# Zero products ahead of TensorE's first work, 128-row products for two sums, and attention steps moved to later chunks, in an eight-core FoX / differential attention / PEER layer

## The chip, the cores and the metric

One Trainium2 chip. The kernel runs as one program on 8 cores (two dies of four). Times are microseconds (us) of the slowest core; lower is better. Profiles are of the slowest core of one execution, core 2 here.

## What is computed

One encoder layer on 512 tokens of width 1024, float32 (DEPTH = 1), cut to what matters:

```python
n = rms_norm(h, mix_norm)
qf, kf, vf, f_logit, qd, kd, vd = split(n @ w_in)          # 8 FoX heads of 64, 8 differential heads of 2 x 32
kf = rms_norm(kf); qf = rms_norm(qf); kd, qd likewise by halves
C = cumsum(log_sigmoid(f_logit + b_f))                     # forget gate
fox  = softmax(qf @ kf.T / 8 + C[t] - C[s], causal) @ vf
diff = (softmax(qd1 @ kd1.T / s + bias) - lam * softmax(qd2 @ kd2.T / s + bias)) @ vd   # chunk causal
h = h + concat(fox, rms_norm(diff) * 0.8) @ w_out
q = rms_norm(h) @ w_query                                  # PEER: 8 heads, top 16 of 128 x 128 experts
h = h + sum_k(gelu(xb . expert_in[idx_k]) * g_k * expert_out[idx_k])
h = h + sigmoid(rms_norm(h) @ w_gate) * (p @ w_ple)
```

## The kernel before

Each core holds 64 query tokens and computes keys and values of all 512 tokens itself; no core talks to another. Engines run fixed programs that meet on semaphores, so the order written for an engine is the order it keeps, and a wait holds back all that stands behind it.

**Start.** Tokens and weight blocks arrive in chunks of 128 rows. ScalarE makes the rounded (fp32r) high part, VectorE or GpSimd the low part, and TensorE takes three products for each (high x high, low x high, high x low). `value_chunk(c)`, with 12 products, and `forget_chunk(c)`, with two (line 596), alternate for c = 0 to 7. The forget weights go through `w_f_parts`, zeroed by GpSimd, filled by ScalarE (line 1012) and VectorE (line 1227).

**Units.** Then TensorE walks through twelve units of 8 chunks with 3 products each (`wide_chunk`). This text counts them from 0 (`K_UNIT`): units 0 to 3 make the keys of the four FoX pairs of heads, units 4 to 7 those of the four differential pairs, units 8 to 11 (8 is `VD_UNIT`) the differential values. `after(u, c, step)` puts all other steps of TensorE behind chunk c of unit u:

- `queries`, then `key_means(0)`, behind chunk 7 of unit 0; `own_forget` behind (1, 2); `turn_queries` behind (1, 7).
- `key_means(n)` behind (n+1, 3): mean of squares of the keys, an eps row (line 655) and two products.
- `pair_scores(n)`: FoX at (n+2, 0), the first at (2, 2); differential at (n+2, 2). A FoX pair takes a product of queries and keys (line 672) and one that adds the forget rows (line 674), a differential pair four (lines 683, 685).
- `turn_weights(n)` at (n+2, 6), for the first FoX pair and the differential ones at (n+2, 7); `fox_values(n)` at (n+3, 0); `diff_values` in units 10 and 11.

A unit writes one of two PSUM banks, so chunk 0 of unit u waits until VectorE has normalized the keys of unit u-2:

```python
elif u - 2 < VD_UNIT:
    pe.wait_ge(k_ready, u - 2 - K_UNIT + 1)
```

`k_ready` is raised by `key_norm(n)` (line 1364), which needs `key_inverse(n)` of ScalarE. ScalarE's order for n is `key_squares(n)`, `weights(n-1)` (exponentials of the pair before), `high_part` of the weight blocks of `BLOCKS_BESIDE[n]` (two for n = 5 and 6, none for 7), `key_inverse(n)`, then for differential pairs `key_high_rows(n)`. VectorE's is `score_max(n-1)`, `weight_diag(n-1)`, `key_norm(n)`, `weights_out(n-1)`, `fox_out(n-1)`, `split_queries(n-1)`, `key_low_rows(n)`.

**After the units**: output projection, PEER queries and top-k, then 64 gathers of expert rows by GpSimd, which the DMA engines carry until some 380 us.

## Time and profile before

| | us |
|---|---|
| median of 3 runs (lowest to highest) | 397.42 (395.98 to 399.04) |
| the profiled execution, as timed | 396.5 |
| its span on the slowest core (2) | 394.3 |
| spans of the 8 cores | 388.2 to 394.3 |
| TensorE busy in the span | 266.8 (68%) |

The execution's time is its span and 2.2 us around it. "Busy" of TensorE is modelled from its issue times: a product of 512 columns shows as 0.39 us where the next one starts 0.23 us behind it, so distances between starts are the better measure.

### The profile page before, as it was taken

What the parts mean: (1) busy time and instruction counts of PE and PEld (TensorE: products, weight loads), DVE (VectorE), ACT (ScalarE), POOL (GpSimd) and SP (SyncE); (2) the same over time, 40 slices, a digit from 0 to 9 for tenths busy, and PEclk for the clock granted to TensorE, in tenths of its full rate; (3) what the DMA queues carried; (4) which work ended last, traced back from release to release, by engine and by line L of the source; (5) the groups of instructions that cost most, each with busy time, mean ns of one, the idle gap of its engine ahead of it and who ended that gap; (6) DMA issues with size and microseconds to landing.
All of it is one profiled execution on the core that took longest, in us unless ns stands there. A gap on an engine that the chain in (4) does not pass through costs nothing.

```text
span 394.3 us, 5016 instructions; the slowest of 8 cores (388.2 to 394.3 us)
## 1 busy us (share of the span) xinstructions
PE 266.8 (68%) x1876; PEld 147.6 (37%) x1876; DVE 219.0 (56%) x564; ACT 104.5 (26%) x229; POOL 122.5 (31%) x103
## 2 busy tenths in 40 slices
PE   2999987999999999988748276423434343333665
PEld 2788454666677677545521021000001000000222
DVE  2632887555746561138299985479455444444442
ACT  3661422534557410121141311112015000000023
POOL 3003334455365000005417444332434423540000
PEclk9999989999989899999955555555555555555869
DMA  7989998469210829599999999999999999999950
GB/s 208 311 261 261 311 291 265 115 192 242 101 55 0 245 86 315 204 305 346 321 333 347 342 338 347 338 344 328 322 334 342 343 340 342 343 334 340 338 189 29
DMA packets 20968, 105.97 MB, mean 269 GB/s; under 512 B 2968, under 2 KB 3512, under 8 KB 12368
## 3 DMA queue, kind: packets, MB, share of 16 engines
q0 software_dynamic: 9360, 67.11, 50.2%
q1 hardware_dynamic: 11584, 38.54, 32.0%
q8 instruction: 15, 0.25, 0.2%
q14 instruction: 9, 0.07, 0.1%
HBM read 105.37 MB, written 0.27 MB: 268 GB/s over the span
## 4 chain that ended last, share of the span: by engine, by line
PE 41%; DMA 36%; DVE 16%; issue 5%; ACT 1%; POOL 0%; SPq 0%; DVEq 0%; POOLq 0%
DMA turned_ring<-in_experts,idx 22%; DMA query_ring<-in_experts,idx 13%; PE banks L814 7%; PE banks L568 6%; PE banks L628 3%; PE banks L629 3%; PE banks L630 3%; PE banks L634 2%; PE banks L974 2%; PE banks L636 2%; PE banks L635 2%; PE banks L704 2%; DVE k_parts L1386 2%; DMA w_raw<-in_w_blocks 1%; PE banks L714 1%
## 5 line engine op out<-in xcount | busy, mean ns | idle before, releaser
L548 POOL DMA_INDIRECT first_ring<-in_experts,idx x30 | 37.4, 1246 | 96.4 <-DVE idx L1585 48.9
L974 PE MATMUL banks<-first_ring,spread 128*32 128x256 f32 x240 | 31.1, 610 | 44.8 <-DVE spread L1647 44.7
L1637 DVE CUSTOM_DVE_ANT_0 first_ring<-x_dup,first_ring 128x1024 f32<-128x1024 f32 x30 | 36.6, 1223 | 27.3 <-DMA first_ring<-in_experts,idx 27.1
L511 POOL TENSOR_TENSOR w_lo<-w_raw,w_hi 128x1024 fp32r<-128x1024 f32 x12 | 29.1, 2433 | 68.0 <-ACT w_hi L993 68.0
L1142 ACT ACTIVATE act_z<-z 128x1 f32<-128x1 f32 x64 | 13.0, 203 | 131.7 <-DVE z L1637 130.5
L974 PE MATMUL banks<-turned_ring,spread 128*32 128x256 f32 x192 | 25.0, 616 | 30.6 <-DVE spread L1647 30.0
L1637 DVE CUSTOM_DVE_ANT_0 turned_ring<-x_dup,turned_ring 128x1024 f32<-128x1024 f32 x24 | 29.4, 1225 | 27.6 <-DMA turned_ring<-in_experts,idx 27.6
L548 POOL DMA_INDIRECT turned_ring<-in_experts,idx x23 | 25.0, 1087 | 33.2 <-PE banks L974 24.5
L974 PEld LDWEIGHTS banks<-first_ring,spread 128*32 128x32 f32 x240 | 5.9, 137 | 68.5 <-DVE spread L1647 67.8
L974 PE MATMUL banks<-query_ring,spread 128*32 128x256 f32 x80 | 10.8, 634 | 25.8 <-DVE spread L1647 25.8
L628 PE MATMUL banks<-nT_hi,w_hi 128*128 128x512 f32 x64 | 28.0, 437 | 0.0
L629 PE MATMUL banks<-nT_lo,w_hi 128*128 128x512 f32 x64 | 26.2, 409 | 0.0
L630 PE MATMUL banks<-nT_hi,w_lo 128*128 128x512 f32 x64 | 26.2, 409 | 0.0
L974 PEld LDWEIGHTS banks<-turned_ring,spread 128*32 128x32 f32 x192 | 5.1, 140 | 50.2 <-DVE spread L1647 47.2
L1637 DVE CUSTOM_DVE_ANT_0 query_ring<-x_dup,query_ring 128x1024 f32<-128x1024 f32 x10 | 12.2, 1225 | 13.4 <-DMA query_ring<-in_experts,idx 13.1
L1647 DVE TENSOR_SCALAR spread<-con,act_z,g_all 128x32 f32<-128x32 f32 x64 | 19.1, 298 | 0.4 <-ACT act_z L1142 0.3
L1079 ACT ACTIVATE p_sb<-p_sb,small 128x512 f32<-128x512 f32 x12 | 8.7, 723 | 37.7 <-DVE small L1411 19.0
L993 ACT CAST w_hi<-w_raw 128x1024 fp32r<-128x1024 f32 x15 | 15.4, 1041 | 12.2 <-DMA w_raw<-in_w_blocks 12.1
L548 POOL DMA_INDIRECT query_ring<-in_experts,idx x10 | 9.4, 940 | 22.0 <-PE banks L974 21.1
L568 PE MATMUL banks<-w_hi,nT_hi 128*128 128x512 f32 x32 | 10.1, 427 | 7.2 <-ACT w_hi L998 7.2
L974 PEld LDWEIGHTS banks<-query_ring,spread 128*32 128x32 f32 x80 | 2.0, 139 | 34.6 <-DVE spread L1647 34.6
L1207 DVE TENSOR_SCALAR v_sb<-banks,small 128x512 f32<-128x512 f32 x8 | 5.8, 749 | 15.8 <-PE banks L636 11.5
(241 smaller groups left out, 546.4 us busy)
## 6 DMA issues: line engine op xcount, KB each, us to landing
w_raw<-in_w_blocks SPq DMA_DIRECT2D x15, 512.0 KB, 9.6
wq_sb<-in_w_q SPq DMA_DIRECT2D x4, 1024.0 KB, 11.9
w_o<-in_w_out SPq DMA_DIRECT2D x4, 1024.0 KB, 8.7
w_query_late<-in_w_query SPq DMA_DIRECT2D x2, 2048.0 KB, 13.1
x_sb<-in_x SPq DMA_DIRECT2D x4, 512.0 KB, 11.8
w_g_early<-in_w_gate SPq DMA_DIRECT2D x1, 2048.0 KB
x_raw<-in_x_t SPq DMA_DIRECT2D x3, 516.0 KB, 8.3
w_query<-in_w_query SPq DMA_DIRECT2D x1, 1536.0 KB, 8.7
```

The costliest lines, as they stand in the source:

```text
L511: nc.gpsimd.tensor_tensor(w_lo[:, s, :], w_raw[:, b % RAW_RING, :], w_hi[:, s, :].bitcast(F32), ALU.subtract).then_inc(lo_made, 1)
L548: nc.gpsimd.indirect_dma_start(out=gathered_rows(j, 0, 2 * D), out_offset=None, in_=experts, in_offset=bass.IndirectOffsetOnAxis(ap=idx[:, ...
L568: return nc.tensor.matmul(banks[:, VF_BANKS[i], :], tokens[:, c, i * P:(i + 1) * P], weight, start=first, stop=last)
L628: nc.tensor.matmul(own, hi, nT_hi[:, c, :], start=first, stop=False)
L629: nc.tensor.matmul(own, hi, nT_lo[:, c, :], start=False, stop=False)
L630: t = nc.tensor.matmul(own, lo, nT_hi[:, c, :], start=False, stop=last)
L814: t = nc.tensor.matmul(banks[quarter(r), bank, at_col:at_col + width], stationary(c), weight(c, r), start=(c == first), stop=(c == last))
L974: t = nc.tensor.matmul(banks[quarter(r), Y_BANKS[j // GROUP_PICKS], 0:QUARTER_D], spread[:, j % 2, :], gathered_rows(j, D + r * QUARTER_D, ...
L993: nc.scalar.copy(w_hi[:, slot(b), :], w_raw[:, b % RAW_RING, :]).then_inc(hi_made, 1)
L1142: nc.scalar.activation(act_z[:, j:j + 1], z[:, j:j + 1], ACT.Gelu).then_inc(act_ready, 1)
L1637: nc.vector.tensor_tensor_reduce(out=rows_in, in0=x_dup[j // GROUP_PICKS][:], in1=rows_in, scale=1.0, scalar=0.0, op0=ALU.mult, op1=ALU.ad ...
L1647: nc.vector.tensor_scalar(spread[:, j % 2, :], ident4, act_z[:, j:j + 1], g_all[:, j:j + 1], ALU.mult, ALU.mult).then_inc(spread_ready, 1)
```

## The change

- **Start.** TensorE first waits for `w_f_parts` to be zeroed and issues 12 products of it with itself (128 x 128 by 512) into a bank used later; ScalarE's write to `w_f_parts` waits for them (`warmed`).
- **Full products.** The eps row moves from rows 64 and 96 of `c_rows` to a tile `e_rows` of its own (zeroed by GpSimd, in the place of `hot_raw`), multiplied by `e_ones` (two rows of ones), 128 rows in place of 64; the forget rows are multiplied with all 128 rows of `head_hot` in place of 40.
- **Moved on TensorE.** `own_forget` to (1, 5), `turn_queries` to (2, 1); the first FoX pair: scores to (2, 5), turning to (3, 1), values to (3, 6); differential scores from (n+2, 2) to (n+2, 4), their turning from (n+2, 7) to (n+3, 1); `diff_values` 0 and 1 some chunks on.
- **VectorE**: `key_norm(1)` ahead of the first pair's weights; `key_low_rows(n)` ahead of `weights_out(n-1)`; one `fox_out` copy in place of four. **ScalarE**: `weights(0)` behind `key_inverse(1)`.
- **Loads**: the second half of the sub-keys (`load_keys(0)`) ahead of the second query weights, chunk 7 of the first query weights with the late ones.

```diff
+                pe.wait_ge(filled, 1)
+                for k in range(WARM_UP):          # 12
+                    t = nc.tensor.matmul(banks[:, ROW_BANK, :], w_f_parts[:, 0, :],
+                                         w_f_parts[:, 0:4, :].rearrange("p c n -> p (c n)"), start=True, stop=True)
+                t.then_inc(warmed, 1)
...
-                    nc.tensor.matmul(banks[:, MEAN_BANK, :], head_hot[OWN:P, 0, :], c_rows[OWN:P, :], start=True,
-                                     stop=False)
+                    nc.tensor.matmul(banks[:, MEAN_BANK, :], e_ones[:], e_rows[:], start=True, stop=False)
...
-                        nc.tensor.matmul(banks[:, S_BANKS[n % 2], :], head_hot[0:LOW_AT + HEADS, n, :],
-                                         c_rows[0:LOW_AT + HEADS, :], start=False, stop=True).then_inc(s_done, 1)
+                        nc.tensor.matmul(banks[:, S_BANKS[n % 2], :], head_hot[:, n, :], c_rows[:], start=False, stop=True).then_inc(s_done, 1)
...
-                after(K_UNIT + 1, 2, own_forget)
-                after(K_UNIT + 1, 7, turn_queries)
+                after(K_UNIT + 1, 5, own_forget)
+                after(K_UNIT + 2, 1, turn_queries)
...
-                    after(u + 2, (0 if n else 2) if n < PAIRS else SCORE_AT, pair_scores, n)     # SCORE_AT, TURN_AT = 2, 7
-                    after(u + 2, (6 if n else 7) if n < PAIRS else TURN_AT, turn_weights, n)
-                    if n < PAIRS:
+                    if n == 0:
+                        after(u + 2, 5, pair_scores, n)
+                        after(u + 3, 1, turn_weights, n)
+                        after(u + 3, 6, fox_values, n)
+                    elif n < PAIRS:
+                        after(u + 2, 0, pair_scores, n)
+                        after(u + 2, 6, turn_weights, n)
                         after(u + 3, 0, fox_values, n)
+                    else:
+                        after(u + 2, SCORE_AT, pair_scores, n)                                   # SCORE_AT, TURN_AT = 4, 1
+                        after(u + 3, TURN_AT, turn_weights, n)
-                after(VD_UNIT + 2, 0, diff_values, 0)
-                after(VD_UNIT + 2, 6, diff_values, 1)
+                after(VD_UNIT + 2, 5, diff_values, 0)
+                after(VD_UNIT + 3, 0, diff_values, 1)
...
+                key_norm(1)
+                pair_weights(0)                  # score_max and weight_diag of a pair
+                weights_out(0)
+                split_queries(0)
+                for n in range(2, 2 * PAIRS):
+                    pair_weights(n - 1)
+                    key_norm(n)
+                    if n >= PAIRS:
+                        key_low_rows(n)
+                    weights_out(n - 1)
+                    if n < PAIRS:
+                        split_queries(n - 1)
+                    if n == PAIRS + 1:
+                        fox_out()
+                value_out(TILES, VD_UNIT)
+                pair_weights(2 * PAIRS - 1)
+                value_out(TILES + 1, VD_UNIT + 1)
+                weights_out(2 * PAIRS - 1)
```

## Rows read from the trace of the kernel before

**Rows 1.** The page's 40 slices: granted TensorE clock and DMA share, in tenths.
```profile
PEclk9999989999989899999955555555555555555869
DMA  7989998469210829599999999999999999999950
```

**Rows 2.** Chain that ended last: start us, length us, what.
```profile
7.20 5.42 PE banks L568 x12
...
13.09 2.72 PE banks L568 x12
```

**Rows 3.** Timeline 0 to 45 us: start us, us, engine, line, operation.
```profile
11.39 0.22 DVE L1227 TENSOR_TENSOR w_f_parts<-w_f,w_f_parts 128x64 fp32r<-128x64 f32 x1
```

**Rows 4.** Timeline 35 to 52 us (idle before it and its releaser in brackets).
```profile
48.54 1.94 PE L644 MATMUL banks<-wq_sb,n_own 128*64 128x512 f32 x8 [0.29 <-DMA wq_sb<-in_w_q]
```

**Rows 5.** Timeline 52 to 75 us, units 1 to 3.
```profile
55.18 0.38 PE L763 MATMUL banks<-con,own_c 8*128 8x8 f32 x2 [1.53 <-DVE own_c L1306]
...
61.33 0.69 DVE L1364 TENSOR_TENSOR kT<-banks,k_ri 128x512 f32<-128x512 f32 x1
...
62.68 0.66 PE L750 MATMUL banks<-con,q_tok 128*128 128x128 f32 x4 [1.24 <-DVE q_tok L1335]
...
66.57 1.10 PE L672 MATMUL banks<-kT,q_hot 128*128 128x512 f32 x2 [1.15 <-DVE q_hot L1357]
...
73.03 0.48 PE L628 MATMUL banks<-nT_hi,w_hi 128*128 128x512 f32 x1
```

**Rows 6.** TensorE's timeline 78 to 80 us, around `key_means(2)`.
```profile
78.12 0.40 PE L630 MATMUL banks<-nT_hi,w_lo 128*128 128x512 f32 x1
78.44 0.49 PE L655 MATMUL banks<-c_rows,head_hot 64*128 64x512 f32 x1
78.87 0.50 PE L659 MATMUL banks<-k_hi,mean_hi 128*128 128x512 f32 x1
...
79.44 0.39 PE L628 MATMUL banks<-nT_hi,w_hi 128*128 128x512 f32 x1
```

**Rows 7.** TensorE's timeline 83 to 86 us, a FoX pair's scores.
```profile
84.06 1.12 PE L672 MATMUL banks<-kT,q_hot 128*128 128x512 f32 x2
85.11 0.50 PE L674 MATMUL banks<-c_rows,head_hot 40*128 40x512 f32 x1
85.54 0.50 PE L628 MATMUL banks<-nT_hi,w_hi 128*128 128x512 f32 x1
```

**Rows 8.** Timeline 73 to 90 us, VectorE, second FoX pair.
```profile
76.69 0.69 DVE L1414 CUSTOM_DVE_ANT_0 p_sb<-banks,f_mask 128x512 f32<-128x512 f32 x1
...
80.94 0.69 DVE L1364 TENSOR_TENSOR kT<-banks,k_ri 128x512 f32<-128x512 f32 x1 [1.54 <-ACT k_ri L1065]
```

**Rows 9.** VectorE's timeline 100 to 104 us, start of unit 6.
```profile
100.43 0.69 DVE L1364 TENSOR_TENSOR kT<-banks,k_ri 128x512 f32<-128x512 f32 x1 [1.41 <-ACT k_ri L1065]
...
103.16 2.38 DVE L1386 TENSOR_TENSOR k_parts<-kT,k_parts 64x512 fp32r<-64x512 f32 x2
```

**Rows 10.** Timelines of VectorE and ScalarE, 105 to 113 us: first differential pair.
```profile
105.57 0.49 DVE L1403 CUSTOM_DVE_ANT_0 p_sb<-banks,d_mask 128x320 f32<-128x320 f32 x1
...
108.78 1.97 ACT L993 CAST w_hi<-w_raw 128x1024 fp32r<-128x1024 f32 x2
...
111.94 0.69 DVE L1364 TENSOR_TENSOR kT<-banks,k_ri 128x512 f32<-128x512 f32 x1 [2.52 <-ACT k_ri L1065]
```

**Rows 11.** Timelines 117 to 126 us: end of unit 7.
```profile
123.42 1.89 PE L704 MATMUL banks<-diag,p_sb 128*128 128x64 f32 x16
...
124.41 0.69 DVE L1364 TENSOR_TENSOR kT<-banks,k_ri 128x512 f32<-128x512 f32 x1 [2.52 <-ACT k_ri L1065]
```

**Rows 12.** Windows: stretch, length, busy us of five engines, granted clock, DMA.
```profile
56.70:60.10 3.40, 3.40 (x10) 2.60 (x9) 3.27 (x5) 2.17 (x3) 1.39 (x1) 0.52 1.05 363
...
101.39:114.37 12.98, 12.48 (x65) 8.95 (x63) 6.70 (x19) 8.38 (x15) 6.21 (x4) 0.87 0.20 60
114.37:125.15 10.78, 10.37 (x49) 7.46 (x48) 6.81 (x18) 5.32 (x11) 4.32 (x4) 1.00 0.07 28
125.15:138.24 13.09, 12.05 (x49) 8.62 (x49) 7.85 (x18) 6.28 (x12) 3.20 (x2) 0.87 0.64 191
138.24:147.24 9.00, 9.00 (x47) 6.96 (x46) 5.84 (x18) 1.63 (x4) 0.00 (x0) 1.00 0.22 65
```

More of the change, by code:

```diff
@@ L182, in layer @@
         ones = sb("ones", [P, P])
+        e_ones = sb("e_ones", [P, P], F32R)
         v_at = at[0]
@@ L278, in layer @@
         n_hi, n_lo, n_own_ready = sem("n_hi"), sem("n_lo"), sem("n_own_ready")
-        vf_part, f_abs = sem("vf_part"), sem("f_abs")
+        vf_part, f_abs, warmed = sem("vf_part"), sem("f_abs"), sem("warmed")
+        e_zero = sem("e_zero")
         wf_hi, wf_lo = sem("wf_hi"), sem("wf_lo")
@@ L322, in layer @@
         BLOCKS_BESIDE = {0: (6, 7), 1: (8,), 2: (9,), 3: (10,), 4: (11,), 5: (12, 13), 6: (14, 15)}
-        EARLY_CHUNKS = (5, 7)
-        SCORE_AT, TURN_AT = 2, 7
+        EARLY_CHUNK = 5
+        WARM_UP = 12
+        SCORE_AT, TURN_AT = 4, 1
         LIFT_GROUP, TURN_GROUP, MEAN_GROUP = 2, 3, 4
@@ L461, in _ @@
                         sp.wait_ge(c_moved, 5)
-                        sp.wait_ge(hot_ready, 2)
                         load_keys(1)
-                        for c in EARLY_CHUNKS:
-                            load_first_query(c, c + 1)
+                        load_first_query(EARLY_CHUNK, EARLY_CHUNK + 1)
+                sp.wait_ge(s_done, PAIRS)
+                load_keys(0)
                 low_made(sp, BLOCKS - 1)
@@ L502, in _ @@
                 nc.gpsimd.memset(c_rows[:].bitcast(F32), 0.0).then_inc(filled, 1)
-                pool.wait_ge(filled, 5)
-                nc.gpsimd.memset(head_hot[OWN:P, 0, :].bitcast(F32), 1.0).then_inc(ones_ready, 1)
+                nc.gpsimd.memset(head_hot[:].bitcast(F32), 0.0).then_inc(filled, 1)
+                nc.gpsimd.memset(e_ones[:].bitcast(F32), 0.0).then_inc(filled, 1)
+                pool.wait_ge(filled, 7)
+                for row in (OWN, OWN + LOW_AT):
+                    nc.gpsimd.memset(e_ones[row:row + 1].bitcast(F32), 1.0).then_inc(ones_ready, 1)
                 def low_part(b):
@@ L1010, in _ @@
                 act.wait_ge(wf_in, 16)
-                act.wait_ge(filled, 1)
+                act.wait_ge(warmed, 1)
                 nc.scalar.copy(w_f_parts[:, :, 0:HEADS], w_f[:]).then_inc(wf_hi, 1)
@@ L1092, in _ @@
                         query_inverse()
+                    if n == 1:
+                        weights(0)
                     if PAIRS <= n < 2 * PAIRS:
@@ L1447, in weights_out, with fox_out, pair_weights @@
                                           banks[:, PT_BANK + n % 2, :]).then_inc(pT_ready, 1)
-                def fox_out(n):
-                    dve.wait_ge(o_done, n + 1)
-                    nc.vector.tensor_copy(oT[:, n, :], banks[:, O_BANK, n * OWN:(n + 1) * OWN]).then_inc(o_out, 1)
+                def fox_out():
+                    dve.wait_ge(o_done, PAIRS)
+                    nc.vector.tensor_copy(oT[:, 0:PAIRS, :].rearrange("p n t -> p (n t)"),
+                                          banks[:, O_BANK, 0:PAIRS * OWN]).then_inc(o_out, 1)
+                def pair_weights(n):
+                    for g in range(tiles_of(n)):
+                        score_max(n, g)
+                    for g in range(tiles_of(n)):
+                        weight_diag(n, g)
                 key_norm(0)
@@ L1456, in _ @@
                 spread_queries()
-                for n in range(1, 2 * PAIRS + 1):
-                    if 1 <= n <= 2 * PAIRS:
-                        for g in range(tiles_of(n - 1)):
-                            score_max(n - 1, g)
-                        for g in range(tiles_of(n - 1)):
-                            weight_diag(n - 1, g)
-                    if n < 2 * PAIRS:
-                        key_norm(n)
-                    if 1 <= n <= 2 * PAIRS:
-                        if n == 2 * PAIRS:
-                            value_out(TILES, VD_UNIT)
-                        weights_out(n - 1)
-                        if n <= PAIRS:
-                            fox_out(n - 1)
-                    if 1 <= n < PAIRS:
-                        split_queries(n - 1)
-                    if PAIRS <= n < 2 * PAIRS:
-                        key_low_rows(n)
-                for t in range(1, TILES):
+                key_norm(1)
[9 more added lines that the diff above has]
+                    if n < PAIRS:
+                        split_queries(n - 1)
+                    if n == PAIRS + 1:
[4 more added lines that the diff above has]
+                weights_out(2 * PAIRS - 1)
+                for t in range(2, TILES):
                     value_out(TILES + t, VD_UNIT + t)
```

27 lines of the change are left out of this document (14 added, 13 removed).

## The prediction

> **What bounds the kernel now.** I read the page's slices first [rows 1]. From slice 19 (some 190 us) the DMA engines are full to the end and TensorE is granted half its clock: the expert gathers set the pace there, and no byte of them changes. They start from what the top-k of the attention's output gives, so a later or earlier end of the twelve units moves the whole end by as much. DMA is nearly idle over the second half of the units, so nothing that moves there hides behind a transfer. The question is how long TensorE takes from 7.2 us to the end of unit 11, some 161 us.
>
> In that stretch I read the chain that ended last [rows 2], then the timelines at each place that the change touches [rows 3 to 11], then windows that begin where chunk 0 of a unit begins [rows 12]. The reader is to see three things there: TensorE is nearly always busy between 73 and 101 us; from unit 6 on it waits on a loop with VectorE and ScalarE; and now and then it runs for 3.4 us at half its clock (0.52 granted, 1.2 GHz [rows 12]), after it had waited.
>
> **Start.** The first 12 products took 5.42 us, those of the next chunk 2.72 us [rows 2]: 0.45 and 0.23 us each, the lower and the higher level of the clock. The twelve zero products fit between the zeroing of `w_f_parts` and 7.2 us, so I expect the first chunk at the higher level, 2.7 us faster. It doesn't carry through: the forget product behind it needs line 1227, which ends at 11.61 us [rows 3], so chunk 1 comes at about 12.1 instead of 13.1. And that 1.0 us ends at the query products, which already wait 0.29 us for their weights from DMA at 48.54 us [rows 4]. I count 0, with bounds of 1.0 us gained (were the load earlier) and 0.7 us lost (were the clock to fall again in the 1.7 us wait). The extra memsets fall on GpSimd, which then waits for work for tens of us; nobody waits for them, nor does ScalarE for `warmed`, as it comes to line 1012 only after 10 us.
>
> **Full products.** A product of 512 columns starts 0.23 us behind the last. Around the 64-row eps product it is 1.32 us from 78.12 to 79.44 for four starts [rows 6], 0.23 of which is the chunk's own: 1.09 for three products, 0.69 if all are full. That is 0.40 saved for each of eight `key_means`. The three products of a FoX pair take 1.48 us [rows 7], of which the 40-row one 0.43; with a full one I take 1.3 us for the pair, and 0.35 saved with what the next product loses too. The Trainium skill weighs against this: TensorE: Matmul & The Clock Gate, section Why this matters for your kernels, has a small-K product last as long as a full one, so that filling up rows saves nothing. The trace disagrees, with 0.43 beside 0.23 us. By the rule the total below would be some 4 us later.
>
> **Units 1 and 2.** TensorE came to `own_forget` 1.53 us before VectorE had its input, and the keys of pair 0 were ready at 61.33 + 0.69 = 62.02 us; then it waited 1.24 us for `turn_queries` and 1.15 us for the first scores [rows 5]. Moved three chunks on, `own_forget` is reached at about 55.3 us, as VectorE has it (55.2), so VectorE's chain behind it, query norms included, stays where it is, and so does 62.02. TensorE ends unit 1 at about 57.7 and now waits there, in front of unit 2 whose bank those keys hold: 4.3 us in one piece. Then, without a wait: eight chunks of 0.68, `turn_queries` 0.66, `key_means` 0.69, scores 1.33. Unit 3 starts at 62.05 + 8.15 = 70.2 us, against 73.03: **-2.8 us**.
>
> **Units 3 to 5** took 101.39 - 73.03 = 28.4 us [rows 5, 12]. Unit 4 can't start until pair 1 has gone through VectorE and ScalarE: from its maximum at 76.69 to the end of the next keys at 81.63 are 4.94 us [rows 8]. Turning pair 0 now lies in unit 3, and VectorE comes to pair 1 only when it has copied that result and split queries: 3.05 us into unit 3, then some 2.7, then 4.94, makes 10.7 us for it. Units 4 and 5 are bound by TensorE, 9.4 less 0.75 each. Together 28.1: **-0.3 us**.
>
> **Unit 6.** `fox_values(3)` needs the copy of pair 3's weights, which now stands behind `key_low_rows(4)`. In the trace that step ended 4.4 us after the keys (105.54 against 101.12) [rows 9], with the copies ahead of it and GpSimd beside it; I take 3.0 and 0.7 for the copy behind. As the keys lead unit 6 by some 0.4 us, the values wait 2.2 us (1.5 to 3.5).
>
> **The loop of units 6 to 8** is where the change decides. From a pair's first maximum to the end of the next keys are 105.57 to 112.63, 7.06 us: two maxima, two exponentials, 1.97 us of two weight blocks on ScalarE, logarithm and exponential, multiplication [rows 10]. With 0.85 us from the first score product to that maximum, 7.9 us. The next unit's chunk 0 waits for the end of it. Before, TensorE had about as much to do meanwhile: scores, five chunks, `key_means` and turning; at 125 us it ended with the turning at the time of the keys (125.15 and 125.10 us [rows 11, 12]). Now scores come two chunks later and the turning lies in the next unit, so 1.7 us of scores and 2.05 us of chunks are left beside 7.9 us: TensorE waits 4.1 us, and what was taken from that place comes back ahead of the next scores. Unit by unit, against [rows 12]:
>
> - Unit 6: 0.68 + 2.2 + 0.6 + 2.05 + 0.69 + 0.68 to the scores, then 7.9: 14.8 against 12.98, **+1.8**.
> - Unit 7: five chunks 3.42, turning 1.73 [rows 11], `key_means` 0.69, then 7.9: 13.7 against 10.78, **+3.0**.
> - Unit 8: the same without the 1.97 us of blocks: 11.8 against 13.09, **-1.3**. TensorE waits 2.2 us.
> - Unit 9 up to the last turning, which now stands behind two chunks of unit 10: 5.15 + 1.7 + 2.05 + 1.73 = 10.6 against 9.00, **+1.6**.
>
> The waits for `key_low_rows` that the trace has in units 6 to 8 are gone in this sum, as VectorE makes the rows earlier. What follows in units 10 and 11 only changes its order. The moved loads cost nothing: sub-keys go out in a stretch where DMA is nearly idle [rows 1], and the 256 KB of chunk 7 lie some 25 us ahead of their use.
>
> **The clock.** Without it the sum is -2.8 - 0.3 + 1.8 + 3.0 - 1.3 + 1.6 = +2.0 us. The measured units hold three stretches of 3.4 us at half clock (at 56.7, and in units 6 and 8, granted 0.87 over 13 us each [rows 12]); they came behind waits of 0.5 to 1.5 us, though not behind each. Such a stretch costs half of 3.4 us, 1.6. The new order has waits of 4.3, 2.2, 4.1, 4.1 and 2.2 us, and what runs after each is in the loop. I take a stretch for each long one and for one of the two short: four, 6.4 us. The Trainium skill (TensorE: Matmul & The Clock Gate, section HAM oscillation) has the clock fall anew at each long wait of a loop, and so speaks against the change too. By it alone the two short waits cost nothing, and the sum is 1.6 us less.
>
> **Sum.** +2.0 + 6.4 = +8.4 us on the profiled execution's 396.5: 404.9. The median of the runs shown lies 0.9 above that execution, so I forecast **405.8 us**. One per cent, 4 us, is about what a measurement of this kernel can tell from no change.
>
> **Rivals.**
> - *The clock holds* (or recovers inside the waits, so that the work after them runs at the higher level). For it: the trace has waits of 1.15 and 1.24 us without a stretch behind [rows 5]. Against: three shorter ones had one. 396.5 + 2.0 = 398.5, to 400 with one stretch; as a median 399.4 to 401. Chance 0.22.
> - *The loop doesn't hold TensorE*, and it goes on being bound by its own products. Then all waits in units 1 to 8 go (1.5, 1.2, 1.2 and some 2 for `key_low_rows`), so do three stretches (4.8), and full products save 4.6: 396.5 - 15.3 = 381, a median of 382. It decides at the point where the chain from scores to the next keys is shorter than the 3.75 us of TensorE's work left beside it. Against it: 7.9 us measured, in program order on both engines. In part it may hold, say 388 to 393. Chance 0.14.
> - *The clock stays low for longer than 3.4 us at a time*, as at the start (5.42 us [rows 2]): a wait falls into the first part of each recovery. Five times 2.7 and +2.0: 396.5 + 15.5 = 412, median 413. Chance 0.16.
> - *Zero products don't raise the clock*: nothing at the end, since the query weights take the gain anyway; it is inside the others.
>
> My forecast's own case has 0.48. The 8-in-10 range takes it whole, the case of a clock that holds, and most of the longer stretches: 397 to 412. Slower by over 1% (over 401.4) are the forecast and the long stretches, less a little: 0.61. Within 1%: 0.26. Faster by over 1%: 0.13.
>
> **What would show it.** The first products at 0.23 us steps; one wait of about 4 us in front of each of units 2, 7 and 8, on the keys of line 1364, and a shorter one before unit 9; a wait for pT inside unit 6; granted clock well below 1 in windows of units 7 to 9; 0.69 us for `key_means`; no waits left on `k_parts`. I am wrong if units 7 and 8 take 11 us or less, if unit 3 doesn't start near 70 us, or if the clock stays at 1.00 there.

## The result and the profile after

The changed kernel takes 407.31 us (median of 4 runs, 407.06 to 415.7; 407.14 without the last) where the kernel before takes 396.79 us (median of 4, 395.98 to 399.04): ratio **1.025**, 95% interval 1.020 to 1.031. The forecast was 405.8 us in a range of 397 to 412. The profiled execution took 407.49 us, its span is 405.6 us (core 0; before 394.3 us on core 2). In some executions of most of these kernels (on one chip 4 of 23 of the kernel before and 4 of 8 of the one with filled waits; whether the filling brings it was not tested) some cores are granted a lower clock over most of the time ahead of the gathers, so that their mean is about 0.70 and not about 0.76, and comparisons leave these executions out or read the other cores.

TensorE is as busy as before, 270.8 us against 266.8, and the gathers behind it keep their length. What differs is where TensorE waits and where its clock falls. The page's slices of after (granted clock and DMA share in tenths, as in [rows 1]):

```profile
PEclk9899996999959699999965555555555555555699
DMA  7979996459130513979999999999999999999970
```

In the stretch of the units (slices 6 to 15, counted from 0) there are a 6, a 5 and a 6, where nothing below 8 stood before; the row of 5s, the gathers' stretch, begins a slice later. Then the start, to be laid beside [rows 2, 3], from TensorE's timelines of before (the first row) and of after:

```profile
12.93 1.07 PE L568 MATMUL banks<-w_hi,nT_hi 128*128 128x512 f32 x4
```
```profile
1.75 5.31 PE L571 MATMUL banks<-w_f_parts 128*128 128x512 f32 x12 [1.75 <-POOL w_f_parts L498]
...
7.33 1.16 PE L581 MATMUL banks<-w_hi,nT_hi 128*128 128x512 f32 x4 [0.28 <-ACT w_hi L1016]
...
12.06 0.50 PE L609 MATMUL banks<-nT_hi,w_f_parts 128*128 128x512 f32 x1 [1.76 <-DVE w_f_parts L1247]
...
12.63 1.12 PE L581 MATMUL banks<-w_hi,nT_hi 128*128 128x512 f32 x4
...
13.56 1.90 PE L581 MATMUL banks<-w_hi,nT_lo 128*128 128x512 f32 x4
```

The zero products take 0.43 us each, the first real ones 0.23 us: the clock is up. The forget product then waits 1.76 us, chunk 1 begins at 12.63 instead of 12.93 us (the 13.09 of [rows 2] is where the chain meets it), and at 13.56 us four products take 1.90 us, 0.43 us each: the clock fell again (granted 0.50 from 13.6 to 16.9 us). Units 1 to 3, TensorE's timeline (compare [rows 5, 6]):

```profile
63.36 0.80 PE L641 MATMUL banks<-nT_hi,w_hi 128*128 128x512 f32 x1 [4.52 <-DVE kT L1384]
...
68.90 0.39 PE L668 MATMUL banks<-e_rows,e_ones 128*128 128x512 f32 x1
69.13 0.39 PE L671 MATMUL banks<-k_hi,mean_hi 128*128 128x512 f32 x1
69.36 0.39 PE L672 MATMUL banks<-k_lo,mean_hi 128*128 128x512 f32 x1
69.58 0.39 PE L641 MATMUL banks<-nT_hi,w_hi 128*128 128x512 f32 x1
...
73.43 0.40 PE L641 MATMUL banks<-nT_hi,w_hi 128*128 128x512 f32 x1
```

There is one wait of 4.52 us in front of unit 2, and the three products of `key_means` take 0.68 us (1.09 before). From unit 6 on, TensorE's rows in 100 to 150 us, with what they waited for (compare [rows 11]; L725 is `fox_values`, L715 the turning, L641 and L647 a unit's chunk 0):

```profile
102.06 0.69 PE L725 MATMUL banks<-pT,v_sb 128*64 128x64 f32 x16 [0.96 <-DVE pT L1466]
...
114.22 0.79 PE L641 MATMUL banks<-nT_hi,w_hi 128*128 128x512 f32 x1 [4.04 <-DVE kT L1384]
...
116.94 3.51 PE L715 MATMUL banks<-diag,p_sb 128*128 128x64 f32 x16
...
132.24 0.50 PE L647 MATMUL banks<-w_hi,nT_hi 128*128 128x512 f32 x1 [4.04 <-DVE kT L1384]
...
134.34 3.51 PE L715 MATMUL banks<-diag,p_sb 128*128 128x64 f32 x16
...
147.94 0.50 PE L647 MATMUL banks<-w_hi,nT_hi 128*128 128x512 f32 x1 [2.51 <-DVE kT L1384]
```

The waits in front of units 7, 8 and 9 are close to the predicted ones (4.1, 4.1 and 2.2 us), and the turning takes 3.51 us where it took 1.89. The loop behind the waits, VectorE's and ScalarE's timelines (compare [rows 10]):

```profile
107.07 0.49 DVE L1423 CUSTOM_DVE_ANT_0 p_sb<-banks,d_mask 128x320 f32<-128x320 f32 x1 [5.06 <-PE banks L696]
...
113.47 0.69 DVE L1384 TENSOR_TENSOR kT<-banks,k_ri 128x512 f32<-128x512 f32 x1 [2.52 <-ACT k_ri L1083]
```
```profile
110.31 1.98 ACT L1011 CAST w_hi<-w_raw 128x1024 fp32r<-128x1024 f32 x2
112.19 0.59 ACT L1081 ACTIVATE k_ri<-banks 128x512 f32<-128x512 f32 x1
112.81 0.63 ACT L1083 ACTIVATE k_ri<-k_ri 128x512 f32<-128x512 f32 x1
```

From the first maximum to the end of the keys are 107.07 to 114.16, 7.09 us (7.06 before): the same loop, now with less work beside it. Windows of after, from chunk 0 to chunk 0 of a unit, and of the first two low stretches (columns as in [rows 12]):

```profile
63.36:68.20 4.84, 4.84 (x13) 3.89 (x14) 1.74 (x5) 1.72 (x3) 3.98 (x3) 0.50 0.88 324
...
100.25:114.22 13.97, 8.97 (x49) 6.02 (x47) 5.55 (x18) 6.10 (x12) 4.08 (x3) 0.94 0.16 53
114.22:122.80 8.58, 8.58 (x28) 7.52 (x29) 4.60 (x4) 2.30 (x4) 3.14 (x2) 0.50 0.47 124
114.22:132.24 18.02, 13.98 (x48) 10.83 (x48) 8.42 (x19) 6.96 (x13) 5.95 (x4) 0.76 0.22 59
...
132.24:147.94 15.70, 13.19 (x47) 10.21 (x47) 8.10 (x18) 5.05 (x11) 3.14 (x2) 0.78 0.42 134
147.94:157.10 9.16, 9.15 (x45) 7.07 (x46) 5.48 (x16) 2.44 (x5) 0.00 (x0) 1.00 0.01 2
```

Units 7 and 8 take 18.02 and 15.70 us where they took 10.78 and 13.09 [rows 12]. With a granted clock of 0.76 and 0.78 over these lengths, the clock was at its lower level (0.5) for 18.02 x 0.24 x 2 = 8.6 and 15.70 x 0.22 x 2 = 6.9 us. Against the kernel before, core 0 stands 0.4 us late at unit 3, 1.1 early at unit 6, 0.2 early at unit 7, **7.1 late at unit 8, 9.7 late at unit 9**, 11.4 late at the last chunk; the span grew by 11.3 us, so what lies behind the units gives or takes next to nothing.

### The profile page after: what moved, and what is told of

It is laid out like the page before. It is cut to its first block, busy times and chain, and to the rows that moved or that the text cites. A ratio compares the mean times of both kernels' runs of the same rounds, so it can differ in the third digit from the quotient of the medians.

```text
span 405.6 us, 5039 instructions; the slowest of 8 cores (402.6 to 405.6 us)
## 1 busy us (share of the span) xinstructions
PE 270.8 (67%) x1888; PEld 156.1 (38%) x1888; DVE 215.6 (53%) x561; ACT 104.1 (26%) x229; POOL 119.0 (29%) x107
## 4 chain that ended last, share of the span: by engine, by line
PE 40%; DMA 40%; DVE 8%; issue 5%; ACT 4%; POOL 1%; SPq 1%; DVEq 0%; POOLq 0%; ACTq 0%
DMA turned_ring<-in_experts,idx 21%; DMA query_ring<-in_experts,idx 17%; PE banks L832 6%; PE banks L581 5%; PE banks L641 4%; PE banks L642 3%; PE banks L643 3%; PE banks L715 2%; PE banks L647 2%; DMA x_raw<-in_x_t 2%; PE banks L648 2%; PE banks L649 2%; PE banks L657 2%; PE banks L992 2%; ACT w_hi L1011 1%
## 5 line engine op out<-in xcount | busy, mean ns | idle before, releaser
L555 POOL DMA_INDIRECT first_ring<-in_experts,idx x30 | 33.2, 1106 | 105.4 <-DVE idx L1612 53.3
L992 PE MATMUL banks<-turned_ring,spread 128*32 128x256 f32 x192 | 24.1, 592 | 28.7 <-DVE spread L1674 28.2
L641 PE MATMUL banks<-nT_hi,w_hi 128*128 128x512 f32 x64 | 28.4, 444 | 9.1 <-DVE kT L1384 9.1
L555 POOL DMA_INDIRECT turned_ring<-in_experts,idx x23 | 23.4, 1019 | 32.4 <-PE banks L992 22.4
L992 PE MATMUL banks<-query_ring,spread 128*32 128x256 f32 x80 | 10.8, 634 | 26.0 <-DVE spread L1674 24.7
L555 POOL DMA_INDIRECT query_ring<-in_experts,idx x10 | 12.3, 1228 | 21.9 <-PE banks L992 21.3
L647 PE MATMUL banks<-w_hi,nT_hi 128*128 128x512 f32 x32 | 14.3, 448 | 6.5 <-DVE kT L1384 6.5
L641 PEld LDWEIGHTS banks<-nT_hi,w_hi 128*128 128x128 f32 x64 | 13.1, 204 | 14.1 <-DVE kT L1384 10.4
L533 POOL TENSOR_TENSOR k_lo<-k_sq,k_hi 128x512 fp32r<-128x512 f32 x8 | 10.5, 1317 | 17.0 <-ACT k_hi L1075 16.8
## 6 DMA issues: line engine op xcount, KB each, us to landing
wq_sb<-in_w_q SPq DMA_DIRECT2D x4, 1024.0 KB, 10.8
x_sb<-in_x SPq DMA_DIRECT2D x4, 512.0 KB, 11.4
```

Of the source, the lines that this page charges most:

```text
L555: nc.gpsimd.indirect_dma_start(out=gathered_rows(j, 0, 2 * D), out_offset=None, in_=experts, in_offset=bass.IndirectOffsetOnAxis(ap=idx[:, ...
L641: nc.tensor.matmul(own, hi, nT_hi[:, c, :], start=first, stop=False)
L647: nc.tensor.matmul(own, n_h, hi, start=first, stop=False)
L992: t = nc.tensor.matmul(banks[quarter(r), Y_BANKS[j // GROUP_PICKS], 0:QUARTER_D], spread[:, j % 2, :], gathered_rows(j, D + r * QUARTER_D, ...
```

## The experiments

"Unit" times are from chunk 0 to chunk 0 on TensorE's timeline, as above. Twelve runs, of eleven kernels, were made in four groups; each group had the kernel before beside it on its chip. The four chips differ, so a time is set against the kernel before of its group.

**Differential scores and turning put back** (the rest of the change stays).

```diff
-        SCORE_AT, TURN_AT = 4, 1
+        SCORE_AT, TURN_AT = 2, 7
...
-                        after(u + 3, TURN_AT, turn_weights, n)
+                        after(u + 2, TURN_AT, turn_weights, n)
```

> The changed kernel with one thing undone: differential scores back behind chunk 2 and their turning behind chunk 7 of the same unit. Theory A (the loop: the place of the differential scores holds back the next keys, TensorE waits some 4 us in front of units 7 and 8, and its clock falls there): those waits go, units 7 and 8 take 10 to 11 us instead of 18.0 and 15.7, and the time falls by 11 to 14 us, to 393 to 396. Theory B (the loss comes from the first pair, the query transposes or VectorE's new order, with 4.5 us of wait in front of unit 2): 404 to 407, as in the changed kernel. What the two leave open: how much of the gain is the clock.

Its profiled execution took 397.15 us, those of the kernel before on that chip 397.79 to 401.12; three others, with cores at a mean clock of 0.70, took 406.95 to 408.16. Theory A had 393 to 396, theory B 404 to 407. TensorE's windows of units 6 to 9 on core 0:

```profile
99.70:111.65 11.95, 10.69 (x64) 7.95 (x63) 5.56 (x18) 6.14 (x12) 4.07 (x3) 1.00 0.15 47
111.65:124.00 12.35, 10.22 (x47) 7.59 (x47) 8.32 (x19) 6.98 (x13) 5.99 (x4) 1.00 0.26 85
124.00:136.62 12.62, 11.55 (x47) 8.55 (x48) 9.33 (x20) 6.31 (x12) 3.17 (x2) 0.86 0.47 167
136.62:145.64 9.02, 9.02 (x46) 6.95 (x46) 5.33 (x17) 1.64 (x4) 0.00 (x0) 1.00 0.33 98
```

By this one execution the place of these two steps is worth about the 10 us, and the other parts of the change come out about even. Units 7 and 8 are longer than the 10 to 11 us expected: the scores again wait for `k_parts`, 1.05 and 1.08 us in all, the keys are still not there when TensorE is done with unit 7 (a wait of 1.08 us), and in unit 8 the clock falls on half of the cores (0.86 here).

**Products of zeros in the waits.** The first of two runs of one kernel.

```diff
+                def keep_busy(n, count):
+                    if n >= 2:
+                        pe.wait_ge(pT_ready, n - 1)
+                    else:
+                        pe.wait_ge(v_out, TILES)
+                    for _ in range(count):
+                        nc.tensor.matmul(banks[:, PT_BANK + n % 2, :], e_ones[:], e_rows[:], start=True, stop=True)
...
+                for u, n, count in ((1, 0, 18), (6, 4, 16), (7, 5, 16), (8, 6, 9)):
+                    after(K_UNIT + u, 7, keep_busy, n, count)
```

They are called products of zeros here, though `e_ones` holds two rows of ones and `e_rows` the two eps rows; all else in the two tiles is zero.

> The changed kernel with products of zeros in the waits: 18 in front of unit 2, 16 in front of units 7 and 8, 9 in front of unit 9 (their results go to a bank that the next step overwrites, so nothing that is computed changes). The loop and its waits stay, only the clock is kept up. Theory A with the clock as a cost of its own: the low stretches behind units 2, 7 and 8 (about 20 us of products at half clock together) go, and the time falls by 8 to 10 us, to 397 to 399; unit 7 then takes 13.5 to 14 us. If the loop alone costs the time and the clock is hidden in it: 405 to 408. If the products of zeros come on top of the waits: 410 or more.

Its six executions took 415.62 to 416.68 us. Their cores with a mean granted clock of 0.77 to 0.78 had spans of 394.3 to 400.1 us, which fits theory A, but the profiled one has none of them (0.71 on all cores); so it was run again, below.

**Keys ahead of the pair's weights**, on ScalarE and VectorE, for the differential pairs after the first.

```diff
                     if n < 2 * PAIRS:
                         key_squares(n)
+                    if n > PAIRS and n < 2 * PAIRS:
+                        key_inverse(n)
                     if n > 1:
                         weights(n - 1)
...
+                    if n > PAIRS:
+                        key_norm(n)
                     pair_weights(n - 1)
```

> The changed kernel with late scores, but the loop cut: for the differential pairs 1 to 3 ScalarE takes the keys' logarithm and exponential ahead of the weights of the pair before, and VectorE the keys ahead of that pair's maxima, so that the next unit's chunk 0 doesn't wait for the scores. Theory A: units 7 and 8 become bound by TensorE at 9.5 to 10 us, unit 6 at 9 to 10, and the time falls by 17 to 20 us, to 387 to 390, below the kernel before. Theory B: 404 to 407. If the weights that now come later hold TensorE at the turning instead: 393 to 400.

Its six executions took 406.34 to 412.37 us. In the profiled one cores 4 to 7 (mean clock 0.70 to 0.71) ended at 406.3 to 408.8 us and cores 0 to 3 (0.75 to 0.76) at 392.0 to 400.3: better than the changed kernel, not the 387 to 390 of theory A. Windows of core 1, units 6 to 8, and its rows of GpSimd and TensorE in 108 to 117 us:

```profile
97.33:107.08 9.75, 8.79 (x49) 6.20 (x47) 4.49 (x14) 3.49 (x7) 1.27 (x1) 1.00 0.22 54
107.08:123.96 16.88, 12.98 (x49) 9.13 (x47) 9.95 (x24) 9.13 (x16) 7.15 (x4) 0.80 0.18 63
123.96:135.59 11.63, 9.99 (x49) 7.44 (x48) 7.67 (x14) 4.79 (x9) 6.52 (x3) 1.00 0.48 163
```
```profile
109.06 5.13 POOL L516 TENSOR_TENSOR w_lo<-w_raw,w_hi 128x1024 fp32r<-128x1024 f32 x2 [8.92 <-ACT w_hi L1011]
114.15 1.71 POOL L533 TENSOR_TENSOR k_lo<-k_sq,k_hi 128x512 fp32r<-128x512 f32 x1
```
```profile
115.92 0.50 PE L671 MATMUL banks<-k_hi,mean_hi 128*128 128x512 f32 x1 [3.90 <-POOL k_lo L533]
```

Unit 6 loses its wait (9.75 us). In unit 7 a new one stands: GpSimd makes the low parts of two weight blocks (5.13 us) ahead of the low part of the squares, and `key_means` waits 3.90 us for that, with a low clock behind it. The loop went, and what took its place ate up most of the gain.

**The zero products alone**, on the kernel before.

```diff
+                pe.wait_ge(filled, 1)
+                for k in range(12):
+                    t = nc.tensor.matmul(banks[:, ROW_BANK, :], w_f_parts[:, 0, :],
+                                         w_f_parts[:, 0:4, :].rearrange("p c n -> p (c n)"), start=True, stop=True)
+                t.then_inc(warmed, 1)
```

> The kernel before with the 12 products of zeros alone. My step: chunk 0 is 2.7 us faster, chunk 1 comes 1.0 us earlier, and that 1.0 us goes into the wait of the query products for their weights: 396 to 397.5, no change. Rival 1: the 1.0 us passes through, 395.5 to 396. Rival 2: the clock falls again in the wait for the forget weights, and the time grows by up to 1 us.

Its five executions took 408.86 to 411.83 us. In the profiled one cores 0 to 3 (mean clock 0.70 to 0.71) ended at 404.7 to 407.9 us and cores 4 to 7 (0.75 to 0.77) at 393.0 to 395.4 (the kernel before on that chip: most cores at 391 to 398). On core 5 chunk 1 began at 12.32 us, 0.7 us earlier than on that core in the profile of before (12.98), and unit 0 at 35.32 instead of 35.97 us; the spans are 393.0 and 392.2. No gain is seen at the end, but one core of one execution on another chip can't tell less than some us.

**ScalarE's weight blocks ahead of the exponentials**, in the changed kernel.

```diff
+                    for b in BLOCKS_BESIDE.get(n, ()):
+                        high_part(b)
                     if n > 1:
                         weights(n - 1)
-                    for b in BLOCKS_BESIDE.get(n, ()):
-                        high_part(b)
```

> The changed kernel, with one edit: ScalarE makes the high parts of the weight blocks ahead of the exponentials of the pair before, where it had been idle for some 4 us, and not behind them. That takes 1.97 us out of the chain from the first maximum to the next keys (7.06 to 5.1 us) for units 6 and 7. Theory A (that loop sets the units, and the clock falls only behind waits of about 4 us): the waits in front of units 7 and 8 shrink from 4.0 to some 2.1 us, like the one in front of unit 9 (2.51 us, behind which the clock held), so the low clock behind them goes with them; unit 6 takes 12.0 us instead of 14.0, unit 7 11.7 instead of 18.0, unit 8 11.8 instead of 15.7; span 405.6 - 12.2 = 393 us, time 395. Theory B (the loop sets the units, but the clock falls behind any wait of 2 us in them): only the 2 x 1.97 us go, span 401.6, time 404. Theory C (something else holds the units): 407, no change.

403.68 us, ratio 1.016 (1.013 to 1.020). The waits shrank as said (2.15 us), yet the clock did not always hold. Windows of units 6 (from 102 us) to 8 on the slowest core, 6:

```profile
102.00:115.88 13.88, 10.02 (x46) 6.78 (x44) 5.74 (x18) 6.39 (x12) 5.96 (x3) 0.88 0.31 76
115.88:129.60 13.72, 11.57 (x47) 8.70 (x48) 6.20 (x19) 7.05 (x13) 5.96 (x3) 0.87 0.22 74
129.60:143.66 14.06, 11.55 (x48) 8.67 (x48) 5.88 (x18) 5.06 (x11) 1.27 (x1) 0.86 0.21 79
```

Unit 7 takes 13.7 us here and 12.2 on the seven other cores, where the clock held behind the same wait; unit 8 takes 14.0 to 15.8. Theory A is right on the loop and too good on the clock: B's span of 401.6 is near what the slowest core has (401.9), though not by B's sum alone, since unit 3 grew as well, from 9.7 to 10.9 us (see the run with the blocks first for the differential pairs only). A wait of 2.1 us is followed by a low clock on some cores and not on others.

**Scores and turning back, and the blocks first.** Both edits above.

> Differential scores and turning back in their old places, as in the run before of that kind, and ScalarE's weight blocks ahead of the exponentials. From the first score product to the next keys are then 0.85 + 5.1 = 6.0 us, and TensorE has 1.7 of scores, 3.4 of chunks, 0.69 of key means and 1.73 of turning beside it: 7.5 us. Theory A (the loop decides only where it is longer than TensorE's work beside it): units 7 and 8 fall from 12.4 and 11.1 to 12.6 us to TensorE's own 9.7 us each, unit 6 to 11.4 with its wait for pT; 4.5 to 6 us less than the 388 to 395 us of that kernel's cores: slowest span 388 to 390, time 391. Theory B (the scores' wait for k_parts, made slower by GpSimd's low parts beside them, takes the loop's place): units 7 and 8 stay at 11 us or more, time 395 to 397.

392.72 us, ratio 0.989 (0.985 to 0.993). Units 7 and 8 take 9.7 us on every core, as worked out: with 6.0 us of loop beside 7.5 us of products, TensorE doesn't wait. Theory A's 391 is missed by 1.7 us, since unit 6 is longer than forecast (12.2 to 15.3 us): in the two kernels with the blocks first TensorE waits some 1.7 us for pT there, and on most cores a low clock follows.

**Without the opening zero products, `fox_values(3)` a chunk later**, otherwise the same.

```diff
-                for k in range(WARM_UP):
-                    t = nc.tensor.matmul(banks[:, ROW_BANK, :], w_f_parts[:, 0, :],
...
-                        after(u + 3, 0, fox_values, n)
+                        after(u + 3, 1 if n == PAIRS - 1 else 0, fox_values, n)
```

> The kernel of the run above without the twelve zero products, and the values of the last FoX pair one chunk later (it waited 0.97 us for pT). Zero products saved nothing at the end, since the query weights come when they come: 0 (bounds 1.0 us lost, 0.7 gained). The wait for pT shrinks to 0.3 us: -0.7. Theory A of the run above: time 390, ratio to the kernel before 0.98. Theory B: 394 to 396, ratio 0.99 to 1.0.

390.47 us, ratio 0.983 (0.981 to 0.986), as theory A said. Unit 6 takes 11.5 us on all cores; the wait for pT in it is 1.03 us on core 0, and not 0.3. Unit 0 begins at 34.8 to 36.3 us on the eight cores, and at 34.9 to 36.2 in the run above, with the zero products: at that point they have brought nothing.

**The full products alone**, on the kernel before.

```diff
-                    nc.tensor.matmul(banks[:, MEAN_BANK, :], head_hot[OWN:P, 0, :], c_rows[OWN:P, :], start=True, stop=False)
+                    nc.tensor.matmul(banks[:, MEAN_BANK, :], e_ones[:], e_rows[:], start=True, stop=False)
...
-                        nc.tensor.matmul(banks[:, S_BANKS[n % 2], :], head_hot[0:LOW_AT + HEADS, n, :],
-                                         c_rows[0:LOW_AT + HEADS, :], start=False, stop=True).then_inc(s_done, 1)
+                        nc.tensor.matmul(banks[:, S_BANKS[n % 2], :], head_hot[:, n, :], c_rows[:], start=False, stop=True).then_inc(s_done, 1)
```

> The kernel before, with the full products alone (eps and forget rows; the chunk of query weights that lay in the place of the eps rows is loaded late). Every order is as before. Theory A (the saving counts where TensorE sets the pace, in units 3 to 5, and is lost in units 6 to 9, which the loop through ScalarE and VectorE sets): units 3, 4 and 5 take 8.6 us each instead of 9.4, units 6 to 9 what they took: -2.3 us, with up to 0.5 more in unit 2; time 394. Theory B (all of the 4.6 us count): 392. Theory C (a product of few rows lasts as long as a full one): 396.5, no change, units 3 to 5 at 9.4 us.

393.61 us (392.75 without one execution of 402.62), ratio 0.990 (0.986 to 0.994). On core 0, unit 3 takes 8.63 us and unit 6 11.37 us:

```profile
73.85:82.48 8.63, 8.63 (x50) 6.61 (x51) 5.08 (x12) 3.22 (x6) 4.85 (x4) 1.00 0.56 182
100.26:111.63 11.37, 10.70 (x65) 7.98 (x64) 6.93 (x20) 6.89 (x13) 4.57 (x4) 1.00 0.15 48
```

From unit 2 to unit 6 that core takes 36.1 us against 38.4 in the profile of before, and 11.4, 11.4, 12.7 and 9.0 against 11.4, 11.4, 13.0 and 9.0 us in units 6 to 9. The time lies between the two theories' 394 and 392 and would allow either. The units speak for A: 2.2 of the 4.6 us are there, where TensorE sets the pace, and little where the loop does; where the rest of the 2.2 to 5.7 us of the interval would lie is not shown. C is out.

**Products of zeros in the waits, again**, on another chip.

> The kernel of the run with products of zeros in the waits once more, on another chip, since its cores showed a disturbed clock there: the changed kernel with products of zeros (18 ahead of unit 2's wait, 16 ahead of those in units 7 and 8, 9 ahead of unit 9's), so that TensorE has work while it waits and the waits themselves stay as long. Theory A (the low clock behind the waits is a price of its own, 2.3 us in unit 2, 4.3 us in unit 7 and 3.9 us in unit 8): the clock holds, units 7 and 8 take 13.7 and 11.8 us as the loop gives them without a low clock, and the span is 405.6 - 8.2 - up to 2.3 = 395 to 397 us, time 398 to 399. Theory B (the units last that long whatever the clock, since ScalarE and VectorE set them): 407, units 7 and 8 at 18.0 and 15.7 us.

It took 397.61 to 399.67 us (four executions; four with cores at 0.71, 411.49 to 413.84), ratio 1.0045 (1.0009 to 1.0081); the profiled one 398.49. Windows of units 2 and 6 to 8, slowest core (1):

```profile
64.45:72.66 8.21, 8.09 (x35) 6.06 (x36) 7.04 (x14) 2.82 (x6) 5.26 (x4) 1.00 0.67 236
99.47:113.44 13.97, 12.57 (x64) 9.02 (x62) 5.55 (x18) 6.13 (x12) 4.08 (x3) 1.00 0.12 39
113.44:127.50 14.06, 13.64 (x64) 10.45 (x64) 8.34 (x19) 6.99 (x13) 6.03 (x4) 1.00 0.21 75
127.50:140.02 12.52, 12.05 (x56) 9.13 (x57) 8.00 (x18) 5.08 (x11) 3.20 (x2) 1.00 0.47 169
```

This run settles what the clock costs. Order and loop are those of the changed kernel, and the keys for unit 7 come as late (unit 6 takes 13.97 us in both), but TensorE works through the waits: granted 1.00 in all four windows, units 7 and 8 at 14.06 and 12.52 us (14.0 and 12.5 on all cores). The low clock alone is worth 18.02 - 14.06 = 4.0, 15.70 - 12.52 = 3.2 and, in unit 2, 10.07 - 8.21 = 1.9 us, 9.0 us in sum before rounding (4.3, 3.9 and 2.3 had been put down); the spans of the two profiled cores differ by 405.6 - 396.7 = 8.9.

**The turning alone moved**: the changed kernel with the scores at chunk 2.

```diff
-        SCORE_AT, TURN_AT = 4, 1
+        SCORE_AT, TURN_AT = 2, 1
```

> The changed kernel with the differential scores back at chunk 2 and their turning left where the change put it, behind chunk 1 of the next unit. From the first score product to the next keys stay 7.9 us; TensorE has 1.7 of scores, 3.4 of chunks and 0.69 of key means beside them, 5.8 us, so it waits 2.1 us in front of units 7 and 8. Theory A (each step taken from beside the loop comes back as a wait and again as work, and the wait costs some low clock): units 7 and 8 take 3 x 0.68 of chunks, 1.73 of turning and 7.9 = 11.7 us (10 in unit 8, without blocks) and 0 to 2.2 us each for the clock as in the run with the blocks first, so 11.7 to 13.9 and 11 to 13; time 398 to 401. Theory B (only the scores' place matters): as with both back, 397. Theory C (only the turning's place matters): 407.

The median is 398.8 us (396.91 to 400.68), ratio 1.0042 (1.0004 to 1.0081). Units 7 and 8 on core 0, then on core 1:

```profile
110.45:122.79 12.34, 9.96 (x47) 7.44 (x48) 8.32 (x19) 6.96 (x13) 5.98 (x4) 1.00 0.34 86
122.79:137.22 14.43, 14.43 (x47) 10.91 (x48) 8.10 (x18) 5.70 (x11) 3.17 (x2) 0.65 0.41 146
```
```profile
110.65:124.23 13.58, 11.55 (x47) 8.76 (x48) 8.43 (x19) 6.96 (x13) 5.95 (x4) 0.87 0.32 78
124.23:136.28 12.05, 11.55 (x47) 8.78 (x47) 8.09 (x18) 5.07 (x11) 3.16 (x2) 0.86 0.50 175
```

As theory A has it: some 2 us of wait in place of 4, and most of the loss gone. B's 397 isn't excluded by the time, only by these waits, which were 0.29 and 1.08 us with both steps back. Behind the waits the clock is low for 0, 10.1, 3.5 or 3.4 us on these two cores (length x what is missing to 1.00 x 2), and for 13.8 us on cores 3 and 7, where unit 7 takes 16.02 us at 0.57. That is more than theory A's 11.7 to 13.9, as the 14.43 us of unit 8 on core 0 are more than its 11 to 13.

**Blocks first for the differential pairs only**, otherwise as the kernel without opening zeros.

```diff
-                    for b in BLOCKS_BESIDE.get(n, ()):
-                        high_part(b)
+                    if n > PAIRS:
+                        for b in BLOCKS_BESIDE.get(n, ()):
+                            high_part(b)
                     if n > 1:
                         weights(n - 1)
+                    if n <= PAIRS:
+                        for b in BLOCKS_BESIDE.get(n, ()):
+                            high_part(b)
```

> The fastest kernel so far (scores and turning back, blocks ahead of the exponentials, no zero products) with the blocks ahead for the differential pairs alone. For the FoX pairs the earlier order had made units 3, 4 and 5 longer: 10.9, 8.8 and 8.9 us where the run with the old block order had 9.7, 8.6 and 8.5. Theory A (there ScalarE waited for a block's bytes or its place with the exponentials queued behind): 1.8 us come back, the units from 6 on stay at 11.5, 9.7 and 9.7; time 388.5, ratio to the kernel before 0.979. Theory B (TensorE would wait as long elsewhere): 390.5, no change.

389.32 us, ratio 0.980 (0.977 to 0.984). Unit 3 is back at 9.66 us, and unit 6 fell too, from 11.5 to 10.8, which theory A didn't have. But ScalarE's wait for bytes or a place, as written there, was not the cause: with the blocks first for all pairs its cast of the block was done by 75.1 us, and the next exponential then waited 5.36 us for VectorE. VectorE's and GpSimd's rows at unit 3, first with the blocks first for all pairs (core 0), then for the differential ones only (core 5):

```profile
76.08 3.14 DVE L1388 CAST q_high<-q_hot 64x512 fp32r<-64x512 f32 x2
```
```profile
76.33 2.61 POOL L516 TENSOR_TENSOR w_lo<-w_raw,w_hi 128x1024 fp32r<-128x1024 f32 x1
```
```profile
75.14 1.02 DVE L1392 CAST q_high<-q_hot 64x512 fp32r<-64x512 f32 x2
```

Two casts take 3.14 us when GpSimd's subtraction falls beside them (it ends at 78.94 us, they at 79.22) and 1.02 us when it doesn't. The maximum of the next pair stands behind them on VectorE, and TensorE, which turns that pair's weights, waited 1.93 us for them in unit 3; with the casts at 1.02 us that wait is gone.

**And 18 products of zeros in front of unit 2**, the one long wait left.

```diff
+                after(K_UNIT + 1, 7, keep_busy, 0, 18)
```

> The fastest kernel so far (scores and turning back, blocks ahead for the differential pairs, no zero products at the start) with 18 products of zeros behind unit 1, in the one long wait that is left: 4.71 us in front of unit 2, behind which the clock is low for some us and unit 2 takes 9.2 to 10.3 us. Theory A (a filled wait keeps the clock; 18 x 0.23 = 4.1 us fit into the wait): unit 2 takes 7.9 to 8.2 us as in the run with all waits filled, 1 to 2 us off, and nothing behind takes it up since units 3 to 8 run on TensorE's own products: time 387 to 388.5, ratio to the kernel before 0.976. Theory B (the gain is lost behind, or the zero products make the keys later): 389.3, ratio 0.98.

**386.06 us** (385.83 without one execution of 404.14), ratio 0.974 (0.970 to 0.977): the fastest of all, and faster than both kernels. Theory A had 387 to 388.5 and a ratio of 0.976. TensorE's rows around unit 2 on core 0:

```profile
58.64 4.24 PE L785 MATMUL banks<-e_rows,e_ones 128*128 128x512 f32 x18
63.99 0.50 PE L636 MATMUL banks<-nT_hi,w_hi 128*128 128x512 f32 x1 [1.10 <-DVE kT L1389]
```

A wait of 1.10 us is left on this core, and unit 2 takes 7.8 to 8.2 us at a granted clock of 1.00; without the zero products it took 9.2 to 10.3 on seven of eight cores.

## Why the prediction was right

Right in sign and mechanism, and inside its range: 407.3 us against 405.8. Point by point, here are the measured terms (core 0 after against core 2 before) beside the predicted ones; several are off and make up for each other.

- *Start*: counted 0. The first chunk took 2.8 instead of 5.3 us, and the forget product took most of that back. The bound "were the clock to fall again in the 1.7 us wait" came true on cores 0 and 1: on core 0 unit 0 began at 37.24 instead of 35.90 us, 1.3 late where the bound said 0.7, and on cores 2 to 7 it began at 34.9 to 35.8 us (35.2 to 36.5 before). The two kernels that differ in the zero products and one later step bear the 0 out for unit 0.
- *Full products*: 0.68 us for `key_means` (0.69 said). In the run with them alone 2.2 of the 4.6 us are seen in units 2 to 5. The rule on products of few rows in the Trainium skill (TensorE: Matmul & The Clock Gate, Why this matters for your kernels) doesn't hold here: by it that run would have shown no change, and it shows 1.0%.
- *Units 1 and 2*: the single wait of 4.3 us came at 4.52. But unit 3 began at 73.43 us (70.95 to 73.43 on the eight cores), not near 70, which the prediction had named as a sign of being wrong. The step that failed is that the keys of pair 0 stay at 62.02 us: unit 2 began at 63.36, 1.3 us late, as unit 1 began 0.6 later (52.04 against 51.41) and the chain from there to the keys took 0.7 longer. The other 1.9 us are the low clock, which stood under its own heading in the sum; with the clock held, unit 2 takes 7.9 to 8.2 us (8.15 said).
- *Units 3 to 5*: -1.5 us (-0.3 said). The 10.7 us for unit 3 were too many; it took 9.65.
- *Unit 6*: +1.0 (+1.8 said); the wait for pT is 0.96, not 2.2 us: the keys led by 0.9 and not 0.4 us, and `key_low_rows` took 1.40 us where [rows 9] had 2.38, GpSimd's subtraction having ended before it.
- *The loop*: the waits are 4.04, 4.04 and 2.51 us against 4.1, 4.1 and 2.2. Without the clock, units 7 and 8 take 14.06 and 12.52 us against 13.7 and 11.8. Unit 9 to the last turning: +1.8 (+1.6). No wait for `k_parts` is left, as said.
- *The clock* is **the mis-sized term**: +6.4 us as four stretches of 1.6. The runs show three on the slowest core, behind the three long waits, worth 1.9, 4.0 and 3.2 us, 9.0 in sum. The count was too high, since 0.96 and 2.51 us of wait were followed by none there, and the window of unit 9 was granted 1.00 where the prediction had it well below (on two of the eight cores unit 9 takes 10.7 instead of 9.2 us, so the longer one was followed by a stretch on those). The size was too low: 3.4 us was the length behind short waits before, and in the units it was 4.8, 8.6 and 6.9 us here. The rival of a clock that stays low longer thus held in part.

The sum without the clock, +2.0, is near what the run with filled waits shows: 398.49 us against 396.5 + 2.0 = 398.5, and by its ratio 1.8 us above the kernel before on its own chip. That agreement is partly luck, since units 3 to 5, unit 6 and the keys of pair 0 differ from their terms, and the slowest core of that run waited 2.21 us for the query weights. The rival "the loop doesn't hold TensorE" is the state that the blocks ahead of the exponentials make once scores and turning are back in their places. Whole it was priced at 382 us, in part at 388 to 393; these kernels took 386 to 393 us.

Three readings in the prediction are off and carry nothing in the sum: the half clock of the gathers begins with slice 20 (197 us), not 19; DMA isn't nearly idle in unit 8 (0.64 [rows 12]); and of the three waits with a low clock behind them the one of 1.53 us [rows 5] is longer, not shorter, than those of 1.15 and 1.24.

## What to carry to other kernels

Before a step is taken from between a chain's start and the product that waits for its end, set the chain's length beside the work that is left there: if the chain is longer, the step comes back as a wait and again as work. On TensorE a low clock can follow the wait: here it cost 2 to 4 us behind each wait of 4 us and more on the slowest core, and from nothing to some 4 us behind waits of 2 (16.02 us in place of 12.34 for unit 7 of one kernel). Products of data that is there anyway, put into the waits, gave 9 of 11 us back. Better is to shorten the chain: with the steps back in their places, 2 us of copying moved to where ScalarE had been idle took units 7 and 8 from 11.1 to 12.7 us down to 9.7, and the kernel below the one before (ratio 0.989).

## What the runs showed of the hardware

- The length of a low clock can't be told from the wait. Behind waits of 2.0 to 2.5 us it was 0, 3.4, 6.9, 10.1 or 13.8 us in the unit, and behind 4.0 us 3.4 (unit 8 on cores 3 and 6 of the changed kernel), 6.9 or 8.6. In those of 6.9 us and more that were read, the turning fell into the low clock as well (3.51 us instead of 1.89). What decides the length stays open; no run varied it by itself.
- Part of a low stretch can lie in the wait, where it costs nothing. On core 0 of the changed kernel the clock fell inside the waits ahead of units 2 and 7 (granted 1.00 from 58.9 to 61.3 and 0.50 from 61.4 to 63.3 us; 1.00 from 110.2 to 112.5 and 0.50 from 112.6 to 114.2), and only 0.8 us behind the one ahead of unit 8 (1.00 from 132.3 to 133.0, 0.50 from 133.1 to 139.8).
- Twelve products of zeros had the clock up when the first real ones came, and 16 to 18 of them held it across waits of 4 us and more; a rest of 0.4 or 1.10 us behind them did no harm (granted 1.00). Behind the opening twelve and one chunk, a wait of 1.76 us was followed by a low clock on core 0, one of 2.04 us in the run with them alone was not on core 5 (0.23 us steps).
- GpSimd beside VectorE: two casts, 1.02 us alone, ended 0.3 us after the 2.61 us subtraction beside them. The Trainium skill (SBUF — State Buffer, Who interferes with whom) has the two share a port as an exclusive lock; the 3.14 us agree with the second cast waiting out the whole subtraction. The rows merge the two casts, so which of them waited isn't seen.
